# Two buffers in place of four for the samples' cached keys and values in a hybrid decoder step, one core of Trainium2

## The chip, the cores and the metric

One Trainium2 chip, one core. The metric is the time of one execution on the device in microseconds. The kernel before takes 1391.27 us, the median of 3 runs (1390.95 to 1392.47).

## The reference

One step of a decoder of 2 layers, for a prompt of 256 tokens and for 8 samples of 4 tokens each (288 columns in all), with the same weights. D is 1024, everything is fp32.

```python
x = LN1(alpha*x + 0.5*SwiGLU_1(x))
z = x @ w_in                                   # cv, cb, cc, lx, lg, q, gl
y_conv = (cb * conv3(cc * cv)) @ conv_out
y_lru  = (RGLRU(conv4(lx)) * gelu(lg)) @ lru_out
s = einsum('bthd,bmhd->bhtm', qh, k_mem) * HEAD_DIM ** -0.5   # 4 heads of 128, 256 memory tokens
p = softmax(s);  o = einsum('bhtm,bmhd->bthd', p, v_mem);  y_att = o @ att_out
g = sigmoid(gl)                                # one gate for each branch
x = LN2(alpha*x + (g0*y_conv + g1*y_lru + g2*y_att) @ w_o)
x = LN3(alpha*x + 0.5*SwiGLU_2(x))
```

The prompt's keys and values are computed from `mem_prompt`. Those of the 8 samples come from the caches `cache_mem_k` and `cache_mem_v`: for each layer and sample 128 x 1024 fp32 words of each, 512 KB.

## The kernel before

The program is written engine by engine, with semaphores between the engines and a fixed order on each. Activations lie transposed, features on the 128 partitions and the 288 tokens in the free dimension. TensorE streams weights as the stationary operand in blocks of 1024 x 256 (8 k-tiles of 128, two tiles of 128 output rows). For accuracy each product is made of three fp32r matmuls of 128x288: the weight's high part by the activation's high and low part, and the weight's low part by the activation's high part (`products`, L444 to L447). The high part of a block is made by ScalarE (L739), the low part by VectorE (L1034). Two blocks are held at a time; SyncE loads the raw halves of block n + 2 (`load_half`, L322, issued on L326) when the low part of block n has been made.

The part around the change is the mixer, branch by branch. In branch b each of four pairs i has a gate block (`gate(b, i)`, L664, 8 k-tiles, 48 matmuls) and a projection block (`project(b, i)`, L672, 4 k-tiles, 24 matmuls). Branch 0 is the short convolution, branch 1 the recurrence, branch 2 the memory attention. The attention's own matmuls are put between these blocks:

- `sample_scores(b)` (L623, matmuls on L629): for sample b, four plain fp32 matmuls, one for each head. Each has a stationary operand of only 32 columns and writes 32 partitions of PSUM bank 6. The spread queries `qz` hold the queries of sample b in its own 4 of the 32 columns and zeros elsewhere, so all 8 samples add up in one bank. The moving operand is the sample's cached keys, 256 columns per head.
- `sample_values(b)` (L633, matmuls on L637): the same for the values, 8 matmuls of 128 columns, with the probabilities spread in `pz`.
- `prompt_scores(i)`, `prompt_transposes(i)` and `prompt_values(i)` (L644, L651, L660) for head i of the prompt.

Before, four samples are taken behind gate (0, 1) and four behind gate (0, 3), and the values of four behind `prompt_values(1)` and of four behind `prompt_values(3)`:

```python
for i in range(PAIRS_D):
    gate(0, i)
    if i % 2:
        for b in range(BATCH):
            sample_scores(i // 2 * BATCH + b)
```

GpSimd loads the caches from its own queue, one 512 KB DMA per sample, in the loop on L416: 8 keys, then 8 values, into `kv[b % BATCH]`. A load of b >= BATCH waits for `kv_used`, which TensorE raises after each sample's last matmul. The four buffers are two of a tile of their own (`kv_more`) and two views into `pool`, a space that is shared with the tiles `cv`, `cb` and `cve` of the convolution; so loads 2 and 3 wait for `conv_done`. Behind the fourth load GpSimd clears `qz` (L424); behind the fourth load of values it waits for the prompt's first probabilities and clears the two `pz` (L428). VectorE reads the scores when all 8 samples are in (L1431), and the values likewise (L1476).

Outside the diff, these lines set the readiness of the first group: ScalarE's tanh of the recurrence gates (L946) and VectorE's copy into `qz` (L1370).

Of the kernel before, what the change touches and what calls it, by code (L numbers as in the profile page):

```python
# [11 lines left out]
P = 128  # L12
HEAD = 128
# [78 lines left out]
def hybrid_decoder_step(nc, I, O, dims):  # L92
    L, NS, TS, TP, M, D, FF, CK, LK, AH = dims
    T = TP + NS * TS
    DC = LW = D // 2
    KD = D // P
    KB = DC // P
    KF = FF // P
    NT = TP // P
    MT = M // P  # L100
# [6 lines left out]
    CX, LX = CK - 1 + TP + NS * CG, LK - 1 + TP + NS * LG_  # L107
# [4 lines left out]
    PAIRS_F, PAIRS_D = KF // 2, KD // 2  # L112
# [16 lines left out]
    with ExitStack() as ctx:  # L129
        def sb(name, shape, dt=F32):  # L130
            return ctx.enter_context(nc.sbuf_tensor(name, shape, dt))

        def sem(name):
            return ctx.enter_context(nc.semaphore(name))
# [23 lines left out]
        cols = sb("cols", [P, L, KB, NCOL])  # L158
        g1 = sb("g1", [P, KB, T])
        sm = sb("sm", [P, 12])  # L160
        KV, BATCH = AH * M, NS // 2
        kv_more = sb("kv_more", [P, 2, KV])
        POOL_WORDS = 2 * KB * LX + 2 * KB * T + KB * T * 2 + KB * CX + 2 * KB * LX
        pool = sb("pool", [P, POOL_WORDS])

        def view(at, *dims):
            n = 1
            for d in dims:
                n *= d
            v = pool[:, at:at + n]  # L170
            assert at + n <= POOL_WORDS
            if len(dims) == 2:
                v = v.rearrange("p (a b) -> p a b", a=dims[0])
            elif len(dims) == 3:
                v = v.rearrange("p (a b c) -> p a b c", a=dims[0], b=dims[1])
            return v
# [8 lines left out]
        o_cv = o  # L185
# [6 lines left out]
        tg = view(o_xc, 2, T)  # L192
        t1 = lxe
        u = y[:, :, :].rearrange("p k t -> p (k t)")[:, 0:KB * CX].rearrange("p (k t) -> p k t", k=KB)
        kv = [kv_more[:, e, :] for e in range(2)] + [view(o_cv + e * KV, KV) for e in range(2)]
        assert BATCH == 4 and 2 * KV <= 2 * KB * T + KB * CX and KV == MT * AH * HEAD
        kv_k = [t.rearrange("p (h m) -> p h m", h=AH) for t in kv]
        kv_v = [t.rearrange("p (t c) -> p t c", t=MT) for t in kv]
        a = o_t2
# [64 lines left out]
        gate_tanh, added, m_hi, m_ready = sem("gate_tanh"), sem("added"), sem("m_hi"), sem("m_ready")  # L264
        col_ready = sem("col_ready")

        kv_in = [sem("kv_in0"), sem("kv_in1"), sem("kv_in2"), sem("kv_in3")]
        kv_used = sem("kv_used")
        qz_zero, qz_ready, s_negmax, s_exp, s_prob, spt_psum, pz_zero, pz_ready, sov_ready, so_psum = (
            sem("qz_zero"), sem("qz_ready"), sem("s_negmax"), sem("s_exp"), sem("s_prob"), sem("spt_psum"),  # L270
# [113 lines left out]
        @block.gpsimd  # L384
        def _(pool_e):
            g = nc.gpsimd
            g.memset(ident[:, :], 0.0).then_inc(consts, 1)
            pool_e.wait_ge(consts, 1)
            g.affine_select(out=ident[:, :], in_=ident[:, :], compare_op=ALU.not_equal, fill=1.0, base=0,
                            pattern=[[-1, P]], channel_multiplier=1).then_inc(consts, 1)  # L390
            g.memset(ones[:, :], 1.0 / D).then_inc(consts, 1)
            for i, c in enumerate((4.0, 2.0, 4.0)):
                g.memset(eps[:, i:i + 1], EPS * c * c).then_inc(consts, 1)
            g.memset(junk[:, :], 1.0).then_inc(consts, 1)
            g.memset(bd[:, :, :, :], 0.0).then_inc(bd_zero, 1)
            pool_e.wait_ge(bd_zero, 1)
            pool_e.wait_ge(x_ready, KD)
            g.dma_start(pts[:, :, :], I["params"]).then_inc(pts_in, 16)

            pool_e.wait_ge(h_ready, 3)  # L400
            g.dma_start(sts[:, :, :, :], I["states"]).then_inc(sts_in, 16)
            g.dma_start(mem[:, :, :], I["mem"]).then_inc(mem_in, 16)
            for l in range(L):
                if l > 0:
                    pool_e.wait_ge(bd_psum, l * 8)
                for j, w in enumerate(("lru_wa", "lru_wx")):
                    for e in range(2):
                        h = P // 2
                        g.dma_start(bd[e * h:(e + 1) * h, j, :, e * h:(e + 1) * h],
                                    I[w][l].rearrange("(k e) a b -> e a k b", e=2)[e]).then_inc(bd_in, 16)  # L410
                pool_e.wait_ge(fill_out, plan.fills_done(l, "k"))
                g.dma_start(O["p_mem_k"][l], kt[:, :, :]).then_inc(k_out, 16)
                pool_e.wait_ge(fill_out, plan.fills_done(l, "v"))
                g.dma_start(O["p_mem_v"][l], vt[:, :, :]).then_inc(v_out, 16)

                for b in range(2 * NS):  # L416
                    if b == 2:
                        pool_e.wait_ge(conv_done, l + 1)
                    if b >= BATCH:
                        pool_e.wait_ge(kv_used, l * (2 * NS) + b - BATCH + 1)  # L420
                    cache = I["cache_k" if b < NS else "cache_v"][l, b % NS]
                    g.dma_start(kv[b % BATCH], cache).then_inc(kv_in[b % BATCH], 16)
                    if b == BATCH - 1:
                        g.memset(qz_flat, 0.0).then_inc(qz_zero, 1)  # L424
                    if b == NS + BATCH - 1:
                        pool_e.wait_ge(p_prob, l * AH + 1)
                        for t in pz_flat:
                            g.memset(t, 0.0).then_inc(pz_zero, 1)  # L428
                if l + 1 < L:
                    pool_e.wait_ge(kv_used, (l + 1) * (2 * NS))  # L430
                    g.dma_start(mem[:, :, :], I["mem"]).then_inc(mem_in, 16)
                pool_e.wait_ge(col_ready, l + 1)
                g.dma_start(O["cols"][l], cols[:, l]).then_inc(col_out, 16)

        @block.tensor
        def _(pe):
# [130 lines left out]
            for l in range(L):  # L567
# [52 lines left out]
                def cached(b):  # L620
                    pe.wait_ge(kv_in[b % BATCH], 16 * (l * (2 * NS // BATCH) + b // BATCH + 1))

                def sample_scores(b):  # L623
                    cached(b)
                    pe.wait_ge(drained, B)
                    pe.wait_ge(bd_tanh, l * 8 + 8)
                    pe.wait_ge(qz_ready, l + 1)
                    for h in range(AH):
                        r = mm(ps[h * GROUP:(h + 1) * GROUP, 6, 0:M], qz[:, b, h, :], kv_k[b % BATCH][:, h, :],  # L629
                               start=b == 0, stop=b == NS - 1)  # L630
                    r.then_inc(kv_used, 1)

                def sample_values(b):  # L633
                    cached(NS + b)
                    for m in range(MT):
                        for h in range(AH):
                            r = mm(ps[h * GROUP:(h + 1) * GROUP, 6, 0:HEAD], pz[m][:, b, h, :],  # L637
                                   kv_v[b % BATCH][:, m, h * HEAD:(h + 1) * HEAD],
                                   start=b == 0 and m == 0, stop=b == NS - 1 and m == MT - 1)
                    r.then_inc(kv_used, 1)  # L640
# [23 lines left out]
                def gate(b, i, between=None):  # L664
                    n = B + 8 * b + 2 * i
                    if (b, i) == (0, 0):
                        pe.wait_ge(drained, n - 1)
                    else:
                        pe.wait_ge(gate_tanh, l * (3 * PAIRS_D) + b * PAIRS_D + i)
                    stream(n, n % 2, KD, x_tiles, 0, ready=between)  # L670
# [5 lines left out]

                for i in range(PAIRS_D):
                    gate(0, i)
                    if i % 2:
                        for b in range(BATCH):  # L680
                            sample_scores(i // 2 * BATCH + b)
                    if i == PAIRS_D - 1:
                        prompt_scores(0)
                    if i == 0:
                        pe.wait_ge(conv_done, l + 1)
                    project(0, i)

                for i in range(PAIRS_D):
                    if i > 0:
                        pe.wait_ge(p_exp, l * (NT * AH) + NT * i)  # L690
                        prompt_scores(i)
                    gate(1, i)
                    if i == 0:
                        pe.wait_ge(s_prob, l + 1)
                        for m in range(MT):
                            r = nc.tensor.transpose(ps[:, 7, m * P:(m + 1) * P], spr[:, m * P:(m + 1) * P], ident[:, :])
                        r.then_inc(spt_psum, 1)
                    prompt_transposes(i)
                    if i == 0:
                        pe.wait_ge(b_ready, l + 1)  # L700
                    project(1, i)
                    if i == 0:
                        pe.wait_ge(pz_ready, MT * (l + 1))
                    prompt_values(i)
                    if i % 2:
                        for b in range(BATCH):
                            sample_values(i // 2 * BATCH + b)

                def sample_outputs(k):
                    if k == KD // 2:  # L710
# [861 lines left out]
```

## Time and profile before

| | |
|---|---|
| median of 3 runs | 1391.27 us |
| the profiled execution's own time | 1389.48 us |
| its span, first to last instruction | 1387.7 us |
| mean granted TensorE clock | 0.998 |
| TensorE matmul busy | 1371.4 us, 99% |
| VectorE busy | 895.7 us, 65% |
| ScalarE busy | 667.6 us, 48% |
| GpSimd busy | 34.8 us, 3% |
| moved by DMA | 243.64 MB, mean 176 GB/s |

Durations of matmuls overlap, since they are pipelined: a 128x288 matmul is listed with 0.29 us while the next starts 0.13 us after it. Starts in a timeline, and the pieces of the chain of work that ended last, tell what TensorE's time goes to. Instructions of the samples are on lines L629 and L637; each fp32 matmul appears there as two rows. A DMA from GpSimd's queue is listed with the time of its issue, some 0.53 us; the landing is told apart.

### The profile page before, as it was taken

The page shows a single profiled execution, that of the slowest core. Times are in us where ns is not written, and L with a number is a line of the kernel's source. Part 1 is how long each engine was busy: PE and PEld are TensorE (multiplying, and loading weights), DVE is VectorE, ACT ScalarE, POOL GpSimd, SP SyncE. Part 2 cuts the span into 40 slices and gives each one's busy share as a digit, 9 for nine tenths or more (in the row PEclk, how much of TensorE's full clock was granted, in tenths as well). Part 3 has the DMA queues.
Part 4 walks back from the last instruction along what each step waited for, and adds up shares of the span by engine and source line. Part 5 has one row for each costly group of instructions (what it writes and reads, how often), then busy time and mean ns, then how long its engine had stood idle before and what let it go on. Part 6 is the DMA issues. An engine that isn't in the chain of part 4 may idle for free.

```text
span 1387.7 us, 26091 instructions
## 1 busy us (share of the span) xinstructions
PE 1371.4 (99%) x10566; PEld 1355.9 (98%) x10566; DVE 895.7 (65%) x1180; ACT 667.6 (48%) x896; POOL 34.8 (3%) x68
## 2 busy tenths in 40 slices
PE   8999999999999999999999999999999999999996
PEld 8999999999999999999999999999999999999996
DVE  5555658487865885554685555585887568655444
ACT  5444446436435664444474444464454455644433
POOL 0100000000100000000000000000001000000000
PEclk9999999999999999999999999999999999999999
DMA  7655455755656555555555554547466553654551
GB/s 253 206 169 166 145 167 162 242 189 169 233 199 196 164 182 167 166 159 161 167 166 183 167 166 141 168 163 241 160 205 221 163 182 124 196 169 167 157 167 55
DMA packets 71968, 243.64 MB, mean 176 GB/s; under 512 B 8128, under 2 KB 8144, under 8 KB 71632
## 3 DMA queue, kind: packets, MB, share of 16 engines
q1 hardware_dynamic: 65232, 219.02, 49.2%
q0 software_dynamic: 5936, 22.01, 4.4%
q10 hardware_dynamic: 720, 1.47, 0.3%
q8 instruction: 59, 0.97, 0.3%
q14 instruction: 21, 0.17, 0.0%
HBM read 238.97 MB, written 3.50 MB: 175 GB/s over the span
## 4 chain that ended last, share of the span: by engine, by line
PE 96%; DVE 2%; issue 1%; DMA 0%; ACT 0%; DVEq 0%; ACTq 0%
PE ps L446 31%; PE ps L447 31%; PE ps L445 30%; PE ps L533 1%; PE ps L605 1%; PE ps L644 1%; PE ps L637 1%; PE ps L629 1%; PE ps L660 0%; DVE wlo L1034 0%; DMA raw<-in_ffn_wg 0%; PE ps L477 0%; PE ps L478 0%; PE ps L482 0%; DVE y L1219 0%
## 5 line engine op out<-in xcount | busy, mean ns | idle before, releaser
L1034 DVE TENSOR_TENSOR wlo<-raw,whi 128x1024 fp32r<-128x1024 f32 (+1 forms) x450 | 509.8, 1141 | 294.6 <-ACT whi L739 290.2
L739 ACT CAST whi<-raw 128x1024 fp32r<-128x1024 f32 (+1 forms) x446 | 438.0, 986 | 467.0 <-PE ps L447 456.6
L445 PE MATMUL ps<-xh,whi 128*128 128x288 f32 (+1 forms) x2144 | 634.7, 296 | 1.2 <-DVE xl L1233 1.2
L446 PE MATMUL ps<-xl,whi 128*128 128x288 f32 (+1 forms) x2144 | 631.2, 294 | 0.0
L447 PE MATMUL ps<-xh,wlo 128*128 128x288 f32 (+1 forms) x2144 | 630.4, 294 | 0.0
L445 PEld LDWEIGHTS ps<-xh,whi 128*128 128x128 f32 x2144 | 404.5, 189 | 3.2 <-DVE xl L1233 1.6
L446 PEld LDWEIGHTS ps<-xl,whi 128*128 128x128 f32 x2144 | 406.5, 190 | 0.7
L447 PEld LDWEIGHTS ps<-xh,wlo 128*128 128x128 f32 x2144 | 405.6, 189 | 0.0
L445 PE MATMUL ps<-hh,whi 128*128 128x288 f32 (+1 forms) x1088 | 321.6, 296 | 0.0
L446 PE MATMUL ps<-hl,whi 128*128 128x288 f32 (+1 forms) x1088 | 319.3, 293 | 0.0
L447 PE MATMUL ps<-hh,wlo 128*128 128x288 f32 (+1 forms) x1088 | 319.0, 293 | 0.0
L446 PEld LDWEIGHTS ps<-hl,whi 128*128 128x128 f32 x1088 | 206.3, 190 | 0.4
L445 PEld LDWEIGHTS ps<-hh,whi 128*128 128x128 f32 x1088 | 205.3, 189 | 1.2 <-issue 0.8
L447 PEld LDWEIGHTS ps<-hh,wlo 128*128 128x128 f32 x1088 | 205.7, 189 | 0.0
L1104 DVE SCALAR_TENSOR_TENSOR pool<-pool,ps 128x576 f32<-128x576 f32 x41 | 30.9, 754 | 56.6 <-ACT pool L778 56.6
L778 ACT ACTIVATE pool<-ps 128x576 f32<-128x576 f32 x41 | 26.7, 651 | 78.0 <-PE ps L447 78.0
L1110 DVE TENSOR_TENSOR pool<-pool,ps 128x576 f32<-128x576 f32 x44 | 33.1, 753 | 34.7 <-PE ps L447 34.7
L1034 DVE TENSOR_TENSOR hl<-pool,hh 128x576 f32 (+3 forms) x54 | 45.2, 844 | 1.0 <-ACT hh L823 0.6
L968 ACT ACTIVATE pool<-ps 128x576 f32<-128x576 f32 x24 | 15.7, 652 | 45.0 <-PE ps L447 45.0
L1150 DVE SCALAR_TENSOR_TENSOR y<-x,ps 128x576 f32<-128x576 f32 x18 | 13.6, 755 | 34.2 <-PE ps L447 34.2
L795 ACT CAST hh<-pool 128x576 f32 (+1 forms) x44 | 29.7, 675 | 1.3 <-DVE pool L1110 1.3
L864 ACT ACTIVATE xh<-y,pts 128x288 fp32r<-128x288 f32 x40 | 20.5, 533 | 18.9 <-DVE y L1225 18.3
(191 smaller groups left out, 747.6 us busy)
## 6 DMA issues: line engine op xcount, KB each, us to landing
raw<-in_w_in SPq DMA_DIRECT2D x96, 512.0 KB, 4.0
raw<-in_ffn_wu SPq DMA_DIRECT2D x88, 512.0 KB, 3.7
raw<-in_ffn_wg SPq DMA_DIRECT2D x86, 512.0 KB, 3.7
raw<-in_ffn_wd SPq DMA_DIRECT2D x80, 512.0 KB, 3.6
raw<-in_w_o SPq DMA_DIRECT2D x16, 512.0 KB, 4.3
raw<-in_ffn_wd SPq DMA_DIRECT2D x16, 256.0 KB, 2.7
raw<-in_w_k_mem SPq DMA_DIRECT2D x8, 512.0 KB, 5.1
raw<-in_w_v_mem SPq DMA_DIRECT2D x8, 512.0 KB, 4.3
```

Source lines behind the costliest of these rows:

```text
L445: mm(out, wh, mh, start=start, stop=False)
L446: mm(out, wh, ml, start=False, stop=False)
L447: return mm(out, wl, mh, start=False, stop=stop)
L533: return mm(ps[:, 4 + kind, 0:T], ones[:, :], tile, start=first, stop=last)
L739: s_.copy(whi[:, s, k0:k1, :], raw[:, s, k0:k1, :]).then_inc(hi_ready, 1)
L778: s_.activation(th[:, :, :], ps[:, 0:2, 0:T], ACT.Tanh, scale=0.5).then_inc(ffn_tanh, 1)
L795: s_.copy(hh[:, bass.ds(i * 2, 2), :], hf[:, :, :]).then_inc(ffn_hi, 1)
L864: return s_.activation(out[:, k, :], y[:, k, :], ACT.Identity, bias=pts[:, l, bc + k:bc + k + 1])
L968: s_.activation(tg[:, :, :], ps[:, 0:2, 0:T], ACT.Tanh, scale=0.5).then_inc(gate_tanh, 1)
L1034: return v.tensor_tensor(out, full, high.bitcast(F32), sub)
L1104: v.scalar_tensor_tensor(sg[:, :, :], th[:, :, :], 1.0, ps[:, 0:2, 0:T], add, mult).then_inc(drained, 1)
L1110: v.tensor_tensor(hf[:, :, :], sg[:, :, :], ps[:, 2:4, 0:T], mult).then_inc(drained, 1)
```

## The change

`kv_more` goes. The caches have two buffers, both in `pool`, and `BATCH` is 2. Both now wait for `conv_done`. TensorE takes two samples behind every gate of branch 0, and the values of two behind `prompt_values` of every head.

```diff
-        KV, BATCH = AH * M, NS // 2
-        kv_more = sb("kv_more", [P, 2, KV])
+        KV, BATCH = AH * M, NS // PAIRS_D
...
-        kv = [kv_more[:, e, :] for e in range(2)] + [view(o_cv + e * KV, KV) for e in range(2)]
-        assert BATCH == 4 and 2 * KV <= 2 * KB * T + KB * CX and KV == MT * AH * HEAD
+        kv = [view(o_cv + e * KV, KV) for e in range(BATCH)]
+        assert BATCH == 2 and 2 * KV <= 2 * KB * T + KB * CX and KV == MT * AH * HEAD
...
-        kv_in = [sem("kv_in0"), sem("kv_in1"), sem("kv_in2"), sem("kv_in3")]
+        kv_in = [sem("kv_in0"), sem("kv_in1")]
...
                 for b in range(2 * NS):
-                    if b == 2:
+                    if b == 0:
                         pool_e.wait_ge(conv_done, l + 1)
...
                     gate(0, i)
-                    if i % 2:
-                        for b in range(BATCH):
-                            sample_scores(i // 2 * BATCH + b)
+                    for b in range(BATCH):
+                        sample_scores(i * BATCH + b)
...
                     prompt_values(i)
-                    if i % 2:
-                        for b in range(BATCH):
-                            sample_values(i // 2 * BATCH + b)
+                    for b in range(BATCH):
+                        sample_values(i * BATCH + b)
```

TensorE's order, layer 0, behind gate (0, 1) in the kernel before (`hh`, `hl` belong to the projection's block, `xh`, `xl` to the gate's; bd_tanh, qz_ready, drained and lo_ready are semaphores of the other engines, kv_in0 to kv_in3 those of the loads):

```order
L446 MATMUL ps<-xl,whi 128x288
L447 MATMUL ps<-xh,wlo 128x288
L629 MATMUL ps<-kv_more,pool 32x256 [waits bd_tanh,qz_ready,drained,kv_in0]
L629 MATMUL ps<-kv_more,pool 32x256 x3
L629 MATMUL ps<-kv_more,pool 32x256 [waits bd_tanh,qz_ready,drained,kv_in1]
L629 MATMUL ps<-kv_more,pool 32x256 x3
L629 MATMUL ps<-pool 32x256 [waits bd_tanh,qz_ready,drained,kv_in2]
L629 MATMUL ps<-pool 32x256 x3
L629 MATMUL ps<-pool 32x256 [waits bd_tanh,qz_ready,drained,kv_in3]
L629 MATMUL ps<-pool 32x256 x3
L445 MATMUL ps<-hh,whi 128x288 [waits lo_ready,drained]
```

Now, behind gate (0, 0); lines are three lower from here on, so L628 is `sample_scores`:

```order
L445 MATMUL ps<-xl,whi 128x288
L446 MATMUL ps<-xh,wlo 128x288
L628 MATMUL ps<-pool 32x256 [waits bd_tanh,qz_ready,drained,kv_in0]
L628 MATMUL ps<-pool 32x256 x3
L628 MATMUL ps<-pool 32x256 [waits bd_tanh,qz_ready,drained,kv_in1]
L628 MATMUL ps<-pool 32x256 x3
L444 MATMUL ps<-hh,whi 128x288 [waits lo_ready,drained,conv_done]
```

A group has two samples in place of four, and such a group stands behind each of the four gates, where before there was one behind the second and fourth.

GpSimd's order in layer 0, before, from the store of the prompt's values on:

```order
L414 DMA out_p_mem_v<-vt 128x1024 [waits fill_out]
L422 DMA kv_more<-in_cache_k 128x1024 x2
L422 DMA pool<-in_cache_k 128x1024 [waits conv_done]
L422 DMA pool<-in_cache_k 128x1024
L424 MEMSET pool 128x1024
L422 DMA kv_more<-in_cache_k 128x1024 [waits kv_used] x2
L422 DMA pool<-in_cache_k 128x1024 [waits kv_used] x2
L422 DMA kv_more<-in_cache_v 128x1024 [waits kv_used] x2
L422 DMA pool<-in_cache_v 128x1024 [waits kv_used] x2
L428 MEMSET pool 128x1024 [waits p_prob]
```

And now:

```order
L413 DMA out_p_mem_v<-vt 128x1024 [waits fill_out]
L421 DMA pool<-in_cache_k 128x1024 [waits conv_done]
L421 DMA pool<-in_cache_k 128x1024
L423 MEMSET pool 128x1024
L421 DMA pool<-in_cache_k 128x1024 [waits kv_used] x6
L421 DMA pool<-in_cache_v 128x1024 [waits kv_used] x2
L427 MEMSET pool 128x1024 [waits p_prob]
L427 MEMSET pool 128x1024
L421 DMA pool<-in_cache_v 128x1024 [waits kv_used] x6
```

Two loads go ahead of the clearing of `qz` instead of four, six key loads wait for a buffer in place of four, and the clearing of `pz` has moved ahead of the third load of values.

## Rows read from the trace of the kernel before

**Rows 1.** The page: TensorE's busy time, and the chain that ended last, by engine.
```profile
PE 1371.4 (99%) x10566; PEld 1355.9 (98%) x10566; DVE 895.7 (65%) x1180; ACT 667.6 (48%) x896; POOL 34.8 (3%) x68
...
PE 96%; DVE 2%; issue 1%; DMA 0%; ACT 0%; DVEq 0%; ACTq 0%
```
**Rows 2.** Waits of PE, whole span: waiter, releaser, total us, times, longest.
```profile
PE ps L442 <- DVE hh L1045: 3.1, 1, 3.1
PE ps L445 <- DVE xl L1233: 1.2, 2, 0.9
PE ps L533 <- DVE y L1206: 0.6, 1, 0.6
PE ps L477 <- DVE wlo L1034: 0.5, 1, 0.5
```
**Rows 3.** Windows: length, busy PE, PEld, DVE, ACT, POOL, clock, DMA share, GB/s.
```profile
328.00:340.00 12.00, 12.00 (x110) 10.91 (x109) 9.85 (x9) 7.40 (x9) 1.31 (x3) 1.00 0.50 151
340.00:360.00 20.00, 20.00 (x171) 19.32 (x174) 17.08 (x22) 7.49 (x10) 1.23 (x3) 1.00 0.74 259
```
**Rows 4.** Timeline of PE, layer 0 (start, duration): projection 0, gate 1, sample scores.
```profile
328.15 0.29 PE L445 MATMUL ps<-hh,whi 128*128 128x288 f32 x1
...
331.31 0.29 PE L445 MATMUL ps<-xh,whi 128*128 128x288 f32 x1
...
337.72 1.07 PE L629 MATMUL ps<-kv_more,pool 128*32 128x256 f32 x16
338.61 1.05 PE L629 MATMUL ps<-pool 128*32 128x256 f32 x16
```
**Rows 5.** Chain that ended last, layer 0: start, length, engine, line, rows.
```profile
337.79 1.86 PE ps L629 x32
339.65 0.33 PE ps L445
...
374.83 0.86 PE ps L660 x4
375.70 0.86 PE ps L644 x4
376.56 0.13 PE ps L445
...
387.37 1.88 PE ps L637 x64
389.25 1.06 PE ps L644 x4
```
**Rows 6.** Timelines of ACT and DVE, layer 0: what the first group needs.
```profile
320.46 2.10 ACT L946 ACTIVATE pool<-ps,der 128x312 f32<-128x312 f32 x4 [1.52 <-PE ps L605]
...
323.70 0.22 DVE L1370 COPY pool<-pool 128x128 f32<-128x128 f32 x1
```
**Rows 7.** Timeline of POOL, layer 0: loads of cached keys.
```profile
300.01 1.05 POOL L422 DMA_DIRECT2D pool<-in_cache_k  x2 [30.23 <-DVE hl L1034]
...
338.69 1.05 POOL L422 DMA_DIRECT2D kv_more<-in_cache_k  x2 [36.66 <-PE ps L629]
```
**Rows 8.** Line L422, issue to landing: pairs at 268.7, 300.0 and 338.7 us; all 32.
```profile
DMA to landing us min/median/max: 6.3/7.1/8.0
...
DMA to landing us min/median/max: 3.6/4.1/4.5
...
DMA to landing us min/median/max: 6.5/6.8/7.2
...
DMA to landing us min/median/max: 3.5/7.0/10.8
```
**Rows 9.** A w_in load of 340.8 us with its landing, ACT's split of it, VectorE's scan.
```profile
raw<-in_w_in SPq DMA_DIRECT2D x1, 512.0 KB, 8.1
...
349.84 1.04 ACT L739 CAST whi<-raw 128x1024 fp32r<-128x1024 f32 x1
...
353.99 2.90 DVE L1426 TENSOR_TENSOR_SCAN pool<-pool 128x312 f32<-128x312 f32 x4
```

## The prediction

> **What bounds the kernel now.** I read the page's busy shares and chain first: TensorE is busy for 99% of the span and the chain that ended last is 96% TensorE [rows 1]. Next the list of what TensorE waited for, over the whole span: a few microseconds at the start and at the layer norms, and no line of the samples' matmuls in it [rows 2]. Then the stretches of the change, by windows: TensorE is busy for 12.00 of 12.00 us and 20.00 of 20.00 us, at full granted clock [rows 3]. So in this part of the mixer only two things count: how long TensorE's own queue of work is, and whether something that it waits for comes late enough to open a gap. VectorE and ScalarE have no say as long as they keep ahead.
>
> **What the groups of sample matmuls cost.** "Group" means the matmuls of consecutive samples between two pieces of full-width work. In the timeline, the 16 rows of two samples' scores follow each other in 338.61 - 337.72 = 0.89 us (8 fp32 matmuls of 32 output rows, two profile rows each) [rows 4]. Four samples are therefore 2 x 0.89 = 1.78 us of pure work. The chain gives the whole price of such a group: 1.86 us for its 32 rows, and the projection's first matmul behind it takes 0.33 us, where a matmul in mid stream takes 0.13 [rows 5]. The part that doesn't depend on the number of samples is (1.86 - 1.78) + (0.33 - 0.13) = 0.28 us. For a group of values the same sum goes against the prompt's scores that come behind it: 1.88 us for the group, then 1.06 us for these, which take 0.86 us where no group stands before them; (1.88 - 1.78) + (1.06 - 0.86) = 0.30 us [rows 5]. TensorE pays this at the way into and out of the narrow matmuls.
>
> **The change, part by part.**
>
> *Two by two behind every gate.* The samples' matmuls stay the same in number and form; only their grouping changes. A layer had two score groups and two value groups of four samples, and has four and four of two. That is two more of each per layer, in two layers: 4 x 0.28 + 4 x 0.30 = 2.3 us, all on TensorE, all on the path. This is the term that I forecast. The waits ahead of a sample's first matmul are the same per sample as before, so I put nothing on them.
>
> One page weighs on this term. The rows show 0.28 to 0.30 us for one way in and out [rows 5]. The Trainium skill, "TensorEngine Tiling (Array Packing)", section "Key Properties", says that a change of tiling mode drains TensorE, which speaks against cutting the groups in two; "TensorE: Matmul & The Clock Gate", "Single matmul latency", puts the fixed part of a lone matmul at 166 ns. An estimate from these pages, two drains a group, is 0.33 us, and 8 of them are 2.7 us. The rows are of this very pair of shapes, so the sum stays with 2.3.
>
> Bounds of the term: nothing, if splitting a group lets each way in and out hide behind the neighbours' queue (the ends of matmuls are modelled in a profile, and 0.08 us of it is a small difference of such ends); and 0.48 us a group, if also a group's first row pays the 0.20 us at each side, which is 3.8 us. I take 2.3, since both the score row and the value row give it independently.
>
> *Score groups where none stood.* A group now stands behind gate 0 of branch 0. It needs the recurrent gates' tanh and the spread queries: these are done at 320.46 + 2.10 = 322.6 us and at 323.9 us [rows 6], and gate 0 ends at 328.15 us [rows 4]. 4.2 us to spare; nothing. The group behind gate 3 gets shorter by two samples, so the samples' softmax starts 0.89 us earlier after that gate; it ends nothing on TensorE. Value groups now stand behind heads 0 and 2 too; behind heads 1 and 3 they shrink by 0.89 us, which was cover for the softmax of the next head. That cover is not needed: at head 0 of the kernel before no group stood there at all, and the prompt's scores followed at once, at 375.70 us [rows 5].
>
> *Two buffers.* The first two loads no longer go early: they now wait for the conv stage, and go at 300.0 us, where the third and fourth went, and these landed 3.6 and 4.5 us after their issue [rows 7, 8]. They are needed at 328.2 us. Nothing. The clearing of the query buffer stays right behind them, at the same 301 us. From then on a load waits for the sample two before it. GpSimd issued its first load 338.69 - 337.72 = 0.97 us after a group began [rows 4, 7], and the next 0.53 us behind it (1.05 us for two). A group of two takes 0.89 + 0.28 = 1.17 us, a projection 331.31 - 328.15 = 3.16 us and a gate 6.3 us (331.31 to the group at 337.72, less its way in) [rows 4]; the next group begins 10.6 us after this one. The load must land within 10.6 - 0.97 = 9.7 us, and the second, which goes 1.5 us after the group's start and is needed 0.45 us into the next, within 10.6 + 0.45 - 1.5 = 9.6 us. Pairs landed in 3.6 and 4.5 us, and in 6.3 and 8.0; the first two of a burst of four in 6.5 and 7.2 [rows 8]. So I expect 1.4 us or more to spare and cost it at nothing. This is the cover with the least left in it: each microsecond beyond 9.6 would stand on the path, three times a layer for the scores. For values the period is longer by the prompt's attention (0.86 us of scores and 0.86 us of values at least [rows 5]), so they are safer. On GpSimd's queue the wait for the prompt's probabilities and the clearing of the two spread buffers now stand behind load 2 of the values and not behind load 4; loads 3 and 4 have to wait for the first value group anyway, and nobody else waits for them.
>
> *Weights.* SyncE's loads share the DMA engines. Beside the burst of four, half a w_in block took 8.1 us to land; ScalarE took it up at 349.84 us without an idle time in front, and TensorE never stopped in that stretch [rows 3, 9]. The new bursts are of two, three per layer in place of one for the scores. Per period of 10.6 us that is two loads of 512 KB of keys beside one w_in and one conv_out block of weights; less at a time than what passed without a gap. Nothing, and no gain either, since nobody waited.
>
> **Sum.** 1389.48 us for the profiled execution (its span is 1387.7) plus 2.3 gives 1391.8 us; the median of the three runs lies 1.8 us above that execution, so 1393.6 us there. I forecast **1393.5 us**, +0.16%. A measurement of this kernel can tell about 0.2%, 2.8 us, from no change, so this is most likely "no change", close to its upper edge.
>
> **Rivals.**
>
> *Late keys (slower).* Mechanism: with two buffers, a load that lands later than 9.6 us after its issue stops TensorE at the wait ahead of the second sample behind gates 1, 2 and 3. For: the last load of a burst of four took up to 10.8 us [rows 8]. Against: that one had three others ahead of it. Price if each took 10.8: 1.2 us x 3 gates x 2 layers = 7.2 us, to 1400.7 us. Chance 7%.
>
> *Late descriptors (slower).* Mechanism: a load out of GpSimd's queue has to wait for VectorE's work in SBUF at its issue. The longest unbroken run that is near is the scan's 2.90 us [rows 9]; 7.2 + 2.9 = 10.1 us, 0.5 us too late, six times: 3.0 us on top, to 1396.5 us. For it speaks only the spread of landings from 3.6 to 8.0 us; against it, that the loads at 300.0 us landed quickly. In the Trainium skill this is "SBUF: two separate sides" of "SBUF — State Buffer": GpSimd can't write descriptors while VectorE holds their shared ports. Chance 4%.
>
> *The split costs nothing (no change).* The way in and out hides, 1391.3 us. For: modelled ends. Against: both kinds of group show it. Chance 11%.
>
> *Smoother loads help (faster).* The only place for a gain would be a wait on weights, and none is in the rows. Chance 3%, at 1388 us.
>
> **How the numbers follow.** The forecast has 75%. Within it the size of the term and the repeatability of the runs (1390.95 to 1392.47 shown) put the result at 1391.5 to 1395.5, and I give a third of it to more than 2.8 us: 0.25. Slower: 0.25 + 0.07 + 0.04 = 0.36. Same: 0.50 + 0.11 = 0.61. Faster: 0.03. The range takes in the free split below and late descriptors above and leaves late keys and the gain out: 1390.8 to 1396.6.
>
> **What would show it.** Right: eight score groups and eight value groups, each pair of samples at 1.0 us or less in the chain, followed by a matmul of 0.33 or a set of 1.06 us; landings of keys under 9.6 us; TensorE with no wait before them. The size is wrong if the first matmul behind a group stands at 0.13. The whole is wrong if the list of waits has the samples' score line waiting for a load of the cached keys, or a projection or gate waiting for its weights' low part.

## The result and the profile after

The kernel takes 1394.22 us, the median of 22 runs, against 1390.98 us for the kernel before in the same comparison: a ratio of 1.0022, with a 95% interval of 1.0016 to 1.0028. That is 3.1 us slower (2.2 to 3.9). The forecast was +2.3 us, or 1393.5 us.

The page's line of busy times and its chain by engine are those of [rows 1], from the page of the kernel after:

```profile
PE 1376.1 (99%) x10566; PEld 1356.7 (97%) x10566; DVE 896.5 (64%) x1180; ACT 667.5 (48%) x896; POOL 34.8 (2%) x68
...
PE 95%; DVE 2%; DMA 1%; issue 1%; ACT 0%; SPq 0%; DVEq 0%; ACTq 0%; POOLq 0%
```

TensorE's own waits, all of them, in the kernel after; lines are three lower than in [rows 2]:

```profile
PE ps L441 <- DVE hh L1042: 3.1, 1, 3.1
PE ps L444 <- DVE xl L1230: 1.1, 2, 0.9
PE ps L444 <- DVE pool L1101: 0.6, 1, 0.6
PE ps L532 <- DVE y L1203: 0.6, 1, 0.6
PE ps L476 <- DVE wlo L1031: 0.3, 1, 0.3
```

No wait stands at the samples' lines (L628, L636), none for a load, and the one new entry, 0.6 us on L444, stands some 21 us into the program, ahead of the first layer's mixer. The loads into the two buffers stay hidden. GpSimd's timeline and the issue-to-landing times answer to [rows 7, 8]; the first landing line is the pair at 1036.8 us, which holds the slowest load, the second is all 32 loads:

```profile
330.30 1.05 POOL L421 DMA_DIRECT2D pool<-in_cache_k  x2 [27.18 <-PE ps L628]
340.99 1.05 POOL L421 DMA_DIRECT2D pool<-in_cache_k  x2 [9.64 <-PE ps L628]
351.69 1.05 POOL L421 DMA_DIRECT2D pool<-in_cache_k  x2 [9.64 <-PE ps L628]
...
DMA to landing us min/median/max: 5.9/7.4/8.8
...
DMA to landing us min/median/max: 3.5/5.8/8.8
```

A period, from one group to the next, is 340.99 - 330.30 = 10.69 us (10.6 was worked out), and a pair's first load goes 0.97 us after its group began. The latest landing, 8.8 us, leaves 0.8 us of the 9.6.

The price is where it was looked for, in the chain (start, length, rows), to be read against [rows 5]:

```profile
329.40 1.00 PE ps L628 x16
330.40 0.33 PE ps L444
...
340.09 1.00 PE ps L628 x16
...
361.48 1.00 PE ps L628 x16
362.48 1.06 PE ps L643 x4
...
376.80 0.86 PE ps L659 x4
377.66 1.01 PE ps L636 x32
378.67 1.06 PE ps L643 x4
```

Two samples take 1.00 us where four took 1.86: the slope is 0.43 us a sample, and 0.14 us would be left over for a group of none. On top of that comes 0.20 us at the matmul behind the group (0.33 us in place of 0.13). The timeline shows one more part. In the text below, a wide matmul is a full-width one of 128x288, and the pitch is the time from the start of one to the start of the next. Of the kernel after, from the last wide matmul of gate 0 to the last of gate 1:

```profile
329.11 0.29 PE L446 MATMUL ps<-xh,wlo 128*128 128x288 f32 x1
329.33 1.07 PE L628 MATMUL ps<-pool 128*32 128x256 f32 x16
330.33 0.40 PE L444 MATMUL ps<-hh,whi 128*128 128x288 f32 x1
330.57 0.30 PE L445 MATMUL ps<-hl,whi 128*128 128x288 f32 x1
...
339.80 0.29 PE L446 MATMUL ps<-xh,wlo 128*128 128x288 f32 x1
```

And of the kernel before, the second and the last wide matmul between its two score groups:

```profile
339.82 0.29 PE L446 MATMUL ps<-hl,whi 128*128 128x288 f32 x1
...
358.36 0.29 PE L447 MATMUL ps<-xh,wlo 128*128 128x288 f32 x1
```

Start to start, the 70 steps in the kernel after take 9.23 us, 131.9 ns each; the 142 steps in the kernel before took 18.54 us, 130.6 ns each. The same wide stream is 1% slower between the groups of two. Over the 142 steps that is 0.19 us a layer.

The difference of the profiled executions is larger than that of the medians: 1394.57 to 1389.48, 5.1 us. To see which part belongs to the change I counted the wide matmuls (the three lines of the products, 9888 in each kernel) and compared the time between the same two of them. Numbers 2150 and 2900, counted from 0, lie ahead of and behind the mixer of layer 0. Before:

```profile
303.70 0.29 PE L447 MATMUL ps<-xh,wlo 128*128 128x288 f32 x1
...
423.80 0.29 PE L447 MATMUL ps<-hh,wlo 128*128 128x288 f32 x1
```

After:

```profile
304.80 0.29 PE L446 MATMUL ps<-xh,wlo 128*128 128x288 f32 x1
...
426.46 0.29 PE L446 MATMUL ps<-hh,wlo 128*128 128x288 f32 x1
```

120.10 us became 121.66: 1.56 us more. Layer 1 (numbers 7150 to 7900) gives 1.56 us again, 3.13 in the two mixers, which agrees with the ratio. The rest came from elsewhere: 0.99 us before the first wide matmul of `products`, 0.1 us from there to the first mixer, and 0.89 us between the mixers.

### The profile page after: what moved, and what is told of

Same layout as the page of the kernel before. It is cut to its first block, busy times and chain, and to the rows that moved or that the text cites. A ratio compares the mean times of both kernels' runs of the same rounds, so it can differ in the third digit from the quotient of the medians.

```text
span 1392.7 us, 26091 instructions
## 1 busy us (share of the span) xinstructions
PE 1376.1 (99%) x10566; PEld 1356.7 (97%) x10566; DVE 896.5 (64%) x1180; ACT 667.5 (48%) x896; POOL 34.8 (2%) x68
## 4 chain that ended last, share of the span: by engine, by line
PE 95%; DVE 2%; DMA 1%; issue 1%; ACT 0%; SPq 0%; DVEq 0%; ACTq 0%; POOLq 0%
PE ps L444 31%; PE ps L446 31%; PE ps L445 30%; PE ps L532 1%; PE ps L643 1%; PE ps L604 1%; PE ps L636 1%; PE ps L628 1%; DMA raw<-in_ffn_wg 1%; PE ps L659 0%; DVE wlo L1031 0%; DMA pts<-in_params 0%; DVE y L1216 0%; PE ps L650 0%; DVE xl L1180 0%
## 5 line engine op out<-in xcount | busy, mean ns | idle before, releaser
L444 PE MATMUL ps<-xh,whi 128*128 128x288 f32 (+1 forms) x2144 | 635.4, 296 | 1.9 <-DVE xl L1230 1.1
L444 PEld LDWEIGHTS ps<-xh,whi 128*128 128x128 f32 x2144 | 404.4, 189 | 4.1 <-DVE xl L1230 1.6
L444 PE MATMUL ps<-hh,whi 128*128 128x288 f32 (+1 forms) x1088 | 322.5, 296 | 0.0
L444 PEld LDWEIGHTS ps<-hh,whi 128*128 128x128 f32 x1088 | 205.2, 189 | 2.8 <-issue 2.5
```

The source lines that it names most:

```text
L444: mm(out, wh, mh, start=start, stop=False)
```

## The experiments

Each profile was measured as above. All figures are microseconds against the kernel before, from the traces; "a + b" is layer 0 and layer 1. A group is a run of consecutive samples, as in the prediction, and "change again" is the kernel after in a second profile.

```
kernel                         scores part  values part  both mixers   between mixers
after                          0.87 + 0.87  0.69 + 0.69     +3.13        +0.89
change again                   0.87 + 0.87  0.69 + 0.69     +3.13        +0.01
grouping alone                 0.87 + 0.87  0.69 + 0.69     +3.13        +0.89
scores by two                  0.87 + 0.87  0.00 + 0.00     +1.75        +0.01
values by two                  0.00 + 0.00  0.69 + 0.69     +1.39         0.00
scores one by one              1.79 + 1.79  0.00 + 0.00     +3.59        +0.01
scores 1, 3, 1, 3              0.71 + 0.73  0.10 + 0.08     +1.61        +0.05
fours behind gates 0 and 2     0.02 + 0.02  0.96 + 0.33     +1.33        +0.89
loads 1 us late                1.39 + 0.88  0.74 + 0.73     +3.75        +0.04
loads 3 us late                3.14 + 2.27  0.69 + 0.73     +6.83        -0.01
loads 6 us late                7.55 + 4.61  0.77 + 0.75    +13.68        +0.89
buffers alone                 16.36 + 16.09 14.56 + 16.39  +63.39        -0.01
```

The split between scores and values is wide matmul number 2544 (7544), in gate (1, 0).

**The two halves of the change: grouping alone.** From the kernel before, with its four buffers:

```diff
-                    if i % 2:
-                        for b in range(BATCH):
-                            sample_scores(i // 2 * BATCH + b)
+                    for b in range(2):
+                        sample_scores(2 * i + b)
...
-                    if i % 2:
-                        for b in range(BATCH):
-                            sample_values(i // 2 * BATCH + b)
+                    for b in range(2):
+                        sample_values(2 * i + b)
```

> Two samples behind every gate, but with the four buffers kept. Theory A (the grouping is the whole cost, the buffers none): the same 3.1 us slower than before as the change, with groups of 1.00 us and the same pitch of 131.9 ns between the wide matmuls behind them. Theory B (the two buffers cost a part, by later loads or a moved pool): 1 us or more less than the change's 3.1 us.

Measured: 1394.45 us, ratio 1.0022 (1.0013 to 1.0031), and +3.13 us in the mixers, the same in each part to 0.01 us. This is Theory A: the grouping is the whole cost, and two buffers and a moved `pool` cost nothing on top.

**Buffers alone.** From the kernel after:

```diff
-                    for b in range(BATCH):
-                        sample_scores(i * BATCH + b)
+                    if i % 2:
+                        for b in range(4):
+                            sample_scores(i // 2 * 4 + b)
...
-                    for b in range(BATCH):
-                        sample_values(i * BATCH + b)
+                    if i % 2:
+                        for b in range(4):
+                            sample_values(i // 2 * 4 + b)
```

> Two buffers, but groups of four behind every second gate as before. The third and fourth sample of a group now wait for a load that is issued 0.97 us after the group began and lands 4 to 8 us later. Theory A: TensorE stops some 4 to 7 us in each of the 4 groups of a layer, 8 in all, so 30 to 55 us slower than before, and it stops at the samples' lines alone. Theory B (loads are hidden anyway): under 3 us.

Measured: 1456.9 us, ratio 1.0477 (1.0461 to 1.0493), 66 us slower: more than the 30 to 55 expected. TensorE's waits, its timeline and its chain at the first group, and two windows (as in [rows 3]):

```profile
PE ps L628 <- DMA pool<-in_cache_k: 21.4, 8, 6.2
PE ps L636 <- DMA pool<-in_cache_v: 19.8, 8, 5.0
...
337.67 1.07 PE L628 MATMUL ps<-pool 128*32 128x256 f32 x16
344.98 1.08 PE L628 MATMUL ps<-pool 128*32 128x256 f32 x8 [6.24 <-DMA pool<-in_cache_k]
346.26 1.08 PE L628 MATMUL ps<-pool 128*32 128x256 f32 x8 [0.20 <-DMA pool<-in_cache_k]
...
347.34 0.54 PE ps L444
347.88 0.24 PE ps L445
348.12 0.24 PE ps L446
...
348.00:356.00 8.00, 8.00 (x54) 8.00 (x54) 4.38 (x5) 1.80 (x3) 0.19 (x1) 0.84 0.62 184
356.00:364.00 8.00, 8.00 (x63) 8.00 (x62) 6.34 (x11) 3.32 (x5) 0.00 (x0) 1.00 0.40 111
```

TensorE stands still for 6.24 us ahead of the third sample, which starts at 344.98 us, and for 0.20 us more ahead of the fourth, at 346.26 us. Then the wide matmuls come every 0.24 us instead of 0.13, the lower of the clock's two levels (1.2 GHz), and the granted clock is 0.84 in that window and 1.00 in the next. The waits sum up to 41.2 us of the 63.4. Of the other 22, 8.9 us lie in the steps from one wide matmul to the next, most of it this clock; the rest lies within the groups and at their ends, where it isn't split between the clock and short waits. So the half of the change that can be seen as harmless is so only together with the other half: the two by two order is what pays for the smaller buffers.

**Which groups: scores, values.** The two loops of the first experiment one at a time.

> Four buffers; scores two by two behind every gate, values in fours as before. Theory A (each added group costs its way in and out, and the scores also slow the wide stream between them): 0.44 us for each of the 4 added groups, 1.7 us slower than before. Theory B (only the 0.28 us per group of the prediction): 1.1 us. A profile tells these apart, the time alone hardly.

> Four buffers; values two by two behind every head, scores in fours as before. Theory A: 0.35 us for each of the 4 added groups, 1.4 us slower than before. Theory B (0.30 each): 1.2 us.

Measured: 1392.63 us, ratio 1.0012 (1.0003 to 1.0021), mixers +1.75 us; and 1391.85 us, ratio 1.0010 (1.0001 to 1.0019), mixers +1.39 us. The mixers give Theory A in both: 0.44 us for an added score group, 0.35 us for an added group of values, and the two add up to the whole (1.75 + 1.39 = 3.14). The times alone wouldn't tell it from Theory B.

**What a group costs: one by one.**

```diff
                 for i in range(PAIRS_D):
                     gate(0, i)
-                    if i % 2:
-                        for b in range(BATCH):
-                            sample_scores(i // 2 * BATCH + b)
+                    sample_scores(2 * i)
+                    if i == PAIRS_D - 1:
+                        sample_scores(2 * i + 1)
...
                     project(0, i)
+                    if i < PAIRS_D - 1:
+                        sample_scores(2 * i + 1)
```

> Four buffers; scores one by one, a sample behind each gate and each projection of branch 0, the last two together behind gate 3: 7 groups a layer where before has 2 and the two by two version 4. Theory C (0.33 us fixed for each added group, independent of size): 5 added groups a layer, 1.7 us, 3.3 us in both layers, and up to 0.5 us more by the pitch, so 3.3 to 4.0 us over before. Rival (what was paid is a cost per change from one size to the other, once per gate): 1.75 us as with twos.

Measured: ratio 1.0034 (1.0020 to 1.0048), mixers +3.59 us, 0.36 us for each of the 10 added groups: Theory C, a fixed part for each group whatever its size.

**Other sizes.**

```diff
-                    if i % 2:
-                        for b in range(BATCH):
-                            sample_scores(i // 2 * BATCH + b)
+                    for b in ((0,), (1, 2, 3), (4,), (5, 6, 7))[i]:
+                        sample_scores(b)
```

> Four buffers, score groups of one, three, one and three samples behind gates 0 to 3. As many groups and samples as in the run with scores two by two, so by Theory C (a group costs a fixed part and 0.43 us per sample, whatever its size) the groups themselves take 0.57 and 1.43 us and sum up to the same, and only the pitch between them can differ. Theory A (pitch by size): neither 131.9 behind all; one value behind ones, another behind threes. Theory B: 131.9 behind all four, +1.75 us in the mixers as with twos.

Measured: ratio 1.0013 (1.0003 to 1.0023), mixers +1.61 us. The chain:

```profile
328.29 0.57 PE ps L629 x8
328.86 0.33 PE ps L445
...
338.46 1.43 PE ps L629 x24
339.90 0.33 PE ps L445
...
349.50 0.57 PE ps L629 x8
```

Groups of 1, 2, 3 and 4 take 0.57, 1.00, 1.43 and 1.86 us, a straight line: 0.14 + 0.43 per sample, as Theory C has it. The pitch of the wide stream behind them was 130.5, 130.5 and 131.8 ns behind gates 0, 1 and 2. Behind groups of one it was both 130.5 and 131.8, so Theory A (the pitch goes by the size) falls, and so does B, since it wasn't 131.9 behind all.

**The same fours, one gate earlier.** `if i % 2:` becomes `if i % 2 == 0:` ahead of the scores.

> Four buffers, groups of four scores as before, but behind gates 0 and 2 in place of 1 and 3. Theory A (the pitch of the wide stream behind a group follows from the group's size): 130.5 ns per wide matmul behind both groups of four, in both layers; nothing is added, and the mixers come out at -0.1 us a layer or equal to before. Theory B (the pitch follows from the place in the program or from the loads beside it): some other pitch behind gate 0 or 2, up to 132 ns, and up to 0.3 us a layer more.

Measured: ratio 1.0020 (1.0010 to 1.0030), though nothing was added. The pitch was 130.5 ns behind gate 0 and 131.9 behind gate 2, both after a group of four: the size doesn't set it. The mixers came out at +1.33 us for another reason, which neither theory had. Waits in 355 to 380 us, and the piece of the chain where it started:

```profile
ACT whi L739 <- DMA raw<-in_w_in: 5.4, 2, 4.9
...
PEld ps L651 <- DVE pool L1461: 0.6, 1, 0.6
...
351.78 8.25 DMA raw<-in_w_in
```

The four loads that follow the second group now meet the loads of the weights. Half a block of weights lands 8.25 us after its issue, ScalarE stands idle for 4.9 us, VectorE, which works in a fixed order, waits for ScalarE's high part ahead of the softmax, and TensorE waits for the probabilities at the transposes. They are done at 371.98 us, where they were done at 370.81 in the kernel before. The group missing behind gate 3 didn't bring TensorE there sooner: it reached the transposes at 371.31 us, against 370.83 before.

**How much is left before a late load shows.** From the kernel after, a spare tile of 4 KB a partition, cleared n = 1, 3 or 6 times ahead of the loads of samples 2, 4 and 6:

```diff
+                    if b in (2, 4, 6):
+                        for m in range(n):
+                            g.memset(spare[:, :], 0.0).then_inc(spared, 1)
+                            pool_e.wait_ge(spared, (3 * l + b // 2 - 1) * n + m + 1)
```

> The change, with GpSimd clearing a spare tile of 4 KB once (about 1.0 us) ahead of each pair of key loads that waits for a buffer, 3 pairs a layer. Theory A (a load of keys may land up to 9.6 us after the time at which it is issued now; the latest landed after 8.8 us): at most the latest of the six pairs is late, by 0.2 us, so 0 to 0.3 us more than the change in the mixers. Rival (the loads are already at the edge, or landings get later with the shift): 1 us for each of 6 pairs, 6 us more than the change.

> The same with three clearings, about 3.1 us. Theory A: from the landings of the change's second loads (5.7, 7.7, 7.3 us in layer 0 and 6.2, 6.6, 8.8 in layer 1) against 9.6 us, the pairs are late by 0, 1.2, 0.8, 0, 0.1 and 2.3 us: 4.4 us more than the change, 2 to 7. Rival: 18 us more.

> The same with six clearings, about 6.2 us. Theory A: late by 2.3, 4.3, 3.9, 2.8, 3.2 and 5.4 us, 22 us more than the change by the waits alone; with the waits as long as those of the run with the buffers alone (4 to 8 us), the granted clock may fall behind them as it did there, which cost up to 2.7 us per wait: 22 to 38 us more. Theory D (the clock falls only behind the longest waits): 22 to 25.

Measured: ratios 1.0033 (1.0019 to 1.0048), 1.0039 (1.0024 to 1.0053) and 1.0125 (1.0104 to 1.0146). In the mixers 0.62, 3.70 and 10.55 us more than the change. TensorE's waits for keys, of the three kernels in turn:

```profile
PE ps L633 <- DMA pool<-in_cache_k: 0.3, 1, 0.3
```
```profile
PE ps L633 <- DMA pool<-in_cache_k: 3.1, 5, 0.9
```
```profile
PE ps L633 <- DMA pool<-in_cache_k: 7.7, 8, 1.7
```

One microsecond is the edge: a single load shows, by 0.3 us in the list. It isn't the one expected, the last of layer 1, but the last in layer 0, and the 0.62 us are twice the most that Theory A allowed, though a tenth of the rival's 6. Three cost 3.7 us, within the 2 to 7 expected and far from the rival's 18. For six both expectations were too high, by a factor of two or more. They took the landings of the unshifted loads; but issued later, five of the six second loads landed faster, within 5.1 to 6.1 us where they had taken 6.2 to 8.8 (the sixth took 6.0 in place of 5.7). The pairs for samples 4 and 5 in layer 0 and layer 1, in the kernel with six:

```profile
DMA to landing us min/median/max: 4.1/4.6/5.2
...
DMA to landing us min/median/max: 4.6/5.0/5.4
```

They were issued at 348.6 and 1039.9 us; in the kernel after, the pairs of the same samples landed in 6.9 to 7.7 and 5.9 to 6.6 us. So a landing can't be carried to another time of issue. That the weights under way beside it make the difference is likely, but no run isolates it. The clock fell in one group, the second of layer 0, though TensorE stood still there for only 1.55 and 0.68 us: the granted clock is 0.78 from 343.5 to 350 us, and the wide steps are 0.24 us at first. In the fourth group it stood still for 1.70 and 0.65 us, and the clock stayed at 1.00 (367 to 372 us). The length of the waits alone doesn't tell when it falls. Both groups, in this order:

```profile
341.60 0.64 PE L633 MATMUL ps<-pool 128*32 128x256 f32 x8 [1.55 <-DMA pool<-in_cache_k]
342.93 1.08 PE L633 MATMUL ps<-pool 128*32 128x256 f32 x8 [0.68 <-DMA pool<-in_cache_k]
...
367.17 0.64 PE L633 MATMUL ps<-pool 128*32 128x256 f32 x8 [1.70 <-DMA pool<-in_cache_k]
368.45 0.64 PE L633 MATMUL ps<-pool 128*32 128x256 f32 x8 [0.65 <-DMA pool<-in_cache_k]
```

**The change once more**, for a second profile.

> The change itself once more, for a second profile. Theory A (the mixers' part is fixed by the program, the rest of the difference of the profiled executions comes and goes): +3.13 us in the two mixers again, to 0.05 us, and in the stages between the layers either +0.9 us again or nothing. Rival (the 0.89 us between the layers belongs to the change): +0.89 us again.

Measured: +3.13 us in the mixers again, and +0.01 us between them. That is Theory A: the 0.89 us isn't the change's. Of the 0.99 us before the first wide matmul, 0.91 came again, and the run with the grouping alone had 0.30; it lies ahead of the first instruction that the change moves, and its cause stays open.

## Why the prediction was right, point by point

**What bounds.** Right. No wait of TensorE lies in either mixer of the kernel after, and only its own queue of work got longer.

**The term.** The mechanism was right, one way in and out of the narrow matmuls for each added group, 8 in all. The size was a quarter too small, 2.3 us where the mixers show 3.13, for two reasons. First, I took the work of four samples as 2 x 0.89 us, from the start of one pair to the start of the next. That step is 0.89 us only behind a group's first pair, since the beginning is in it; a sample is worth 0.43 us, four sizes say so, and the fixed part is 0.34 us a group and not 0.28 to 0.30. For scores at the change's sizes it is the 0.224 us step into the group, the group's 1.001 and the 0.237 out of it, less two wide steps and two samples; for values, where a group adds 1.209 us with two samples and 2.082 with four, it is twice the first less the second. Eight times 0.34 is 2.7 us: 0.4 of the 0.8 missed. Second, the pitch of the wide stream between the groups, 0.19 us a layer, is the other 0.4, and the sum had no term for it. Together they make the 0.44 us of a score group; in the values' part the pitch hardly changes, and a group comes to 0.35. The estimate from the Trainium skill, "TensorE: Matmul & The Clock Gate" with "TensorEngine Tiling (Array Packing)", two drains or 0.33 us a group, was nearer to the fixed part of 0.34 us than my reading of the rows, and its 2.7 us nearer to 3.13. That the fixed part is a drain is not shown by this: no run takes the change of tiling mode apart from the change of data type.

**Bounds of the term.** 0 to 3.8 us; 3.13 lies inside, nearer to the upper.

**Score groups where none stood.** Right for readiness. What I wrote of the group behind gate 3, that its shortening ends nothing on TensorE, held for a group cut to two. What no group there would do stays open: the run with the fours behind gates 0 and 2 lost 0.96 us in layer 0, but with late weights, and they explain the wait at the transposes.

**Two buffers.** Right: no wait for a load, period 10.69 us, latest landing 8.8 of 9.6 us. The spare 1.4 us were 0.8, and the run with one more microsecond shows the edge.

**Weights.** Right for the change. "Less at a time than what passed without a gap" wasn't a safe reason, though: the run with the fours moved has the same bursts as before, only in another place, and there they delay the weights to where it counts.

**The rivals.** Late keys didn't come. Their price of 1.2 us a gate had no clock in it; where TensorE waited 6.2 us, it also lost speed behind the wait. Late descriptors: no such cost came, since no load was late. The mechanism isn't seen either, though the issues, 0.53 us in all loads, don't speak to it. The packet records do: the first packet of the pair of 351.69 us went out 2.9 us after the issue, that of the pair of 340.99 us 1.3 us after it, yet VectorE was idle from 351.8 to 352.5 us, behind the former, and busy at the latter. What held the pair is open. The free split is ruled out: the ways in and out are real and add up over 4, 8 or 10 added groups. No gain from smoother loads.

**The chances.** At 3.1 us the result lies on the "slower" side of the 2.8 by 0.3 us, and I gave that side 0.36. The term came out at 80% of its upper bound; I should have looked at what could push it up, the pitch above all.

## What to carry to other kernels

On an engine that is busy without a gap, count the changes of the kind of work, not only the work: here each time that the full-width stream was left for 32-column matmuls cost 0.34 us, whatever the size of the group. Take a fixed cost from two group sizes, never from one size and a step inside it. Smaller buffers are free only as long as the order of use gives each load its time; work out that time, compare it with the slowest landing among other traffic, and expect that a missed load can cost the clock behind the wait too.

## What the runs showed of the hardware that I hadn't expected

- The same stream of wide matmuls runs at one of several steady speeds between 130.5 and 132.3 ns a step (130.5, 131.7, 131.9 and 132.2 are common) for as long as nothing interrupts it; each narrow group can set it anew. In the runs without late loads or weights it repeats from layer to layer to 0.1 ns. Neither the size of the group nor its gate sets it: with single samples it was 130.5 in the projections and 131.9 in the gates, and behind the group of gate 0 it was 131.9 after two samples and 130.5 after four or one. Nor does the program alone: with the loads 1 us late it was 131.9 behind gate 2 in layer 0 and 130.5 in layer 1. What does is open.
- Between the mixers the time went up by 0.89 us in some executions and not in others, the change among both; the wide steps there were 132.2 instead of 131.7 ns from layer 0's last norm to layer 1's first, some 1600 matmuls. In the runs with the fours moved and with the loads 6 us late it was the stretch of some 1500 matmuls ahead of that norm instead. The 0.89 us are over a quarter of the effect looked for, and come from no edit. A difference of two profiles has to be taken stretch by stretch.
